# Reordering masks, state sums, sigmoids and loads at the end of a chunked scan, and three waits ahead of it

**Profiler page.** The page is one execution under the profiler, slowest core; times in us unless marked ns, Lnnn a source line. Parts: engine busy times, 40 slices in busy tenths (PEclk is TensorE's granted clock), DMA queues, the critical chain, the costliest instruction groups (busy, mean ns, idle before and its releaser), DMA issues.

```text
span 2083.2 us, 34891 instructions
## 1 busy us (share of the span) xinstructions
PE 1976.8 (95%) x14301; PEld 1891.5 (91%) x14301; DVE 985.2 (47%) x1943; ACT 764.5 (37%) x1644; POOL 242.4 (12%) x358
## 2 busy tenths in 40 slices
PE   6999999999989999999999899999999878989997
PEld 5999999999989999999999889668999878979997
DVE  6205676525465444443337684003555564454423
ACT  6223444223353333333655223115655622132202
POOL 1001112100101010112112100001221111100000
PEclk9999999999999999999999999999999888999998
DMA  8212233211112121212255784774546644464422
GB/s 263 68 44 63 63 94 94 85 49 51 40 29 69 39 71 39 89 45 90 89 170 198 238 263 146 251 247 132 161 159 195 199 144 152 141 199 145 132 84 106
DMA packets 175871, 257.18 MB, mean 123 GB/s; under 512 B 20262, under 2 KB 121446, under 8 KB 175686
## 3 DMA queue, kind: packets, MB, share of 16 engines
q1 hardware_dynamic: 153456, 187.97, 28.8%
q0 software_dynamic: 22256, 66.98, 9.5%
HBM read 188.13 MB, written 66.76 MB: 122 GB/s over the span
## 4 chain that ended last, share of the span: by engine, by line
PE 85%; DMA 4%; DVE 4%; ACT 4%; issue 2%; SPq 0%; POOL 0%; DVEq 0%; ACTq 0%; POOLq 0%
PE bank L2405 21%; PE bank L2406 21%; PE bank L2407 21%; PE bank L2605 3%; PE bank L2578 2%; PE bank L2561 2%; PE bank L2709 2%; PE bank L2819 1%; PE bank L2539 1%; PE bank L2642 1%; PE bank L2503 1%; PE bank L2504 1%; PE bank L2596 1%; PE bank L2863 1%; PE bank L2827 1%
## 5 line engine op out<-in xcount | busy, mean ns | idle before, releaser
L2405 PE MATMUL bank<-hT_hi,w_hi 128*128 128x352 f32 x1536 | 515.9, 336 | 15.3 <-DVE acc L2250 5.6
L2407 PE MATMUL bank<-hT_hi,w_lo 128*128 128x352 f32 x1536 | 504.1, 328 | 0.0
L2406 PE MATMUL bank<-hT_lo,w_hi 128*128 128x352 f32 x1536 | 503.7, 328 | 0.0
L2405 PE MATMUL bank<-w_hi,hT_hi 128*128 128x256 f32 x1560 | 454.8, 292 | 0.0
L2406 PE MATMUL bank<-w_lo,hT_hi 128*128 128x256 f32 x1560 | 442.7, 284 | 0.0
L2407 PE MATMUL bank<-w_hi,hT_lo 128*128 128x256 f32 x1560 | 442.0, 283 | 0.0
L2405 PEld LDWEIGHTS bank<-hT_hi,w_hi 128*128 128x128 f32 x1536 | 296.5, 193 | 29.3 <-issue 8.6
L2407 PEld LDWEIGHTS bank<-w_hi,hT_lo 128*128 128x128 f32 x1560 | 297.8, 191 | 0.4
L2406 PEld LDWEIGHTS bank<-hT_lo,w_hi 128*128 128x128 f32 x1536 | 297.6, 194 | 0.6
L2405 PEld LDWEIGHTS bank<-w_hi,hT_hi 128*128 128x128 f32 x1560 | 297.0, 190 | 1.1
L2406 PEld LDWEIGHTS bank<-w_lo,hT_hi 128*128 128x128 f32 x1560 | 297.0, 190 | 1.0
(11 more groups left out here) (435 smaller groups left out, 2942.5 us busy)
## 6 DMA issues: line engine op xcount, KB each, us to landing
w_raw<-in_w_in SPq DMA_DIRECT2D x96, 512.0 KB, 5.0
kvring<-in_cache_win_kv SPq DMA_DIRECT2D x98, 256.0 KB, 4.6
feat_T<-fstage POOLq DMA_DIRECT2D x40, 528.0 KB, 4.2
fstage<-feat_T SPq DMA_DIRECT2D x16, 528.0 KB, 4.4
xc<-feat_T SPq DMA_DIRECT2D x8, 1024.0 KB, 5.8
sums<-sum_T SPq DMA_DIRECT2D x32, 256.0 KB, 4.6
o_rows<-obuf POOLq DMA_DIRECT2D x48, 132.0 KB, 2.0
mo<-o_rows SPq DMA_DIRECT2D x24, 264.0 KB, 3.1
```

Source lines behind the costliest of these rows:

```text
L2405: pe.matmul(out, xh(k), wh(k), start=(k == 0), stop=False)
L2406: pe.matmul(out, xh(k), wl(k), start=False, stop=False)
L2407: ins = pe.matmul(out, xl(k), wh(k), start=False, stop=(k == nk - 1))
```

**Old kernel.**

| | before |
|---|---|
| median of 3 runs | 2081.29 us (2080.51 to 2082.31) |
| profiled execution | 2084.93 us, span 2083.2 us |
| PE (TensorE) busy | 1976.8 us, 95% |
| DVE (VectorE) busy | 985.2 us, 47% |
| ACT (ScalarE) busy | 764.5 us, 37% |
| POOL (GpSimd) busy | 242.4 us, 12% |
| chain of waits | PE 85%, DMA 4%, DVE 4%, ACT 4%, issue 2% |

**Task.**

```python
h = _rmsnorm(x, norm_in_w)
u = h @ w_in
z_ssd, xbc, dt_raw, qkv, z_att, q_mem, z_mem, gate_raw = _split_in(u)
y_ssd, new_conv, new_ssm = _ssd_branch(z_ssd, xbc, dt_raw, ...)   # chunked scan, 128 tokens a chunk
...                                                               # y_att: dilated attention, y_mem: attention to 256 rows
gates = jax.nn.sigmoid(gate_raw).reshape(b, t, N_BRANCHES, D_MODEL)
merged = (gates[:, :, 0] * (y_ssd @ w_br_ssd) + gates[:, :, 1] * (y_att @ w_br_att)
          + gates[:, :, 2] * (y_mem @ w_br_mem))
y = _rmsnorm(x + merged @ w_out, norm_f_w)
```

```python
cb = jnp.einsum('bclgn,bcsgn->bclsg', cm, bm)
y_diag = jnp.einsum('bclsg,bclsge,bcsgep->bclgep', cb, lmat, xdt)
st = jnp.einsum('bclgn,bclge,bclgep->bcgepn', bm, decay_out, xdt)
...
y_off = jnp.einsum('bclgn,bcgepn,bclge->bclgep', cm, prev, jnp.exp(acs))
```

**Change tried.** It is an edit of the order, with the semaphore counts that go with it; arithmetic and traffic stay the same. At the scan's end the splits of the attention output move behind the last masks but one, the state's first half is summed ahead of y for the last two chunks, two weights' low halves, one gate's sigmoid and two gate loads move, and the loads for "p2" wait for the store of their own parity alone. Ahead of that, the norm weight's load counts on a semaphore of its own, the spare copies of "perm" become a step in front of the last "pv", and low halves that fell among the keys' turns go some steps later.

```diff
@@ plan()
             if h == 0 and g in PASS_AT:
                 sched.insert(len(sched) - 1, ("perm", PASS_AT[g]))
+                last_pv = max(i for i, s in enumerate(sched) if s[0] == "pv")
+                sched.append(sched.pop(last_pv))
+                sched.insert(last_pv - 1, ("spare", PASS_AT[g]))
...
-    behind(("feat", g, 1, 1), 0, [("ya", 3), ("ya", 4)])
-    behind(("feat", g, 1, 2), 0, [("yal", 6), ("ya", 5)])
-    behind(("ssd", NB - 2, 1), 0, [("p1g", 0, 0), ("yal", 7), ("ya", 6), ("p1g", 0, 1)])
-    behind(("ssd", NB - 2, 2), 0, [("ya", 7), ("yal", 8)])
-    behind(("p1", g + 1, 0, 0, 0), 0, [("ya", 8), ("low", g)])
+    behind(("ssd", NB - 2, 2), 0, [("ya", 3), ("ya", 4), ("low", g), ("ya", 5), ("yal", 6), ("yal", 7), ("p1g", 0, 0), ("p1g", 0, 1)])
+    behind(("ssd", NB - 2, 3), 0, [("ya", 6), ("yal", 8), ("ya", 7)])
+    behind(("p1", g + 1, 0, 0, 2), 0, [("ya", 8)])
+    behind(("ssd", NB - 1, 4), 0, [("low", g + 1)])
+    behind(("ssd_sy",), 0, [("p1s", 5, 1)])
+    behind(("p1", g + 4, 0, 0, 2), 0, [("low", g + 3)])
+    sched.remove(("p1g", 6, 1))
+    sched.insert(sched.index(("ybl", 0)), ("p1g", 6, 1))
...
         later = [k for k in range(i + 1, min(i + 16, len(sched))) if sched[k][0] == "pv" and units[sched[k][1]][0] == "att" or sched[k][0] == "ssd" and sched[k][2] == 3]
+        keys = [k for k in range(i + 1, min(i + 40, len(sched))) if sched[k][0] == "skey"]
+        if keys and keys[0] < i + 4:
+            later = keys[5:6]
+        if sched[i - 1][0] == "perm":
+            later = later[1:]
@@ SyncE
-                        sp.dma_start(normw[:, 1, :], io["norm_in_w"].partition_broadcast(P)).then_inc(s_x[2], 16)
+                        sp.dma_start(normw[:, 1, :], io["norm_in_w"].partition_broadcast(P)).then_inc(s_par, 16)
...
                     if ft == 0:
                         sp.wait_ge(s_yal, max(yb_done(1, N_YA), yb_done(2, N_YA)))
-                        for i in range(2):
-                            sp.wait_ge(s_p1st[i], 16 * KT8 // 2)
                     else:
                         sp.wait_ge(s_m, 3 * ft)
+                    sp.wait_ge(s_p1st[ft % 2], 16 * (ft // 2 + 1))
@@ ScalarE
-                    act.wait_ge(s_x[i % NXIN], 16 * (i // NXIN + 1) + 16 * (i % NXIN == 2))
+                    act.wait_ge(s_x[i % NXIN], 16 * (i // NXIN + 1))
...
+                elif s[0] == "spare":
+                    act.wait_ge(s_fst[0], feat_done_stores(stored_feats[s] + 1))
+                    act.wait_ge(s_hlo, 2 * n_norm)
+                    link(act.activation(fwide[:, 0, :], hTw[:, 0, :].bitcast(F32), ACT.Copy))
                 elif s[0] == "perm":
                     act.wait_ge(s_pj, proj_before[s])
-                    for j in range(2):
-                        act.wait_ge(s_fst[j], feat_done_stores(stored_feats[s] + 1 - j))
-                    if s[1] == 0:
-                        act.wait_ge(s_hlo, 2 * n_norm)
-                    link(act.activation(fwide[:, 0, :], hTw[:, 0, :].bitcast(F32), ACT.Copy))
...
-                elif s[0] == "p1" and s[4] == 0:
-                    ft = chunks[s[1]][1] + s[2]
+                elif s[0] == "p1s" or s[0] == "p1" and s[4] == 0:
+                    ft, br = (s[1], s[2]) if s[0] == "p1s" else (chunks[s[1]][1] + s[2], s[3])
+                    if s[0] == "p1" and ("p1s", ft, br) in sched:
+                        continue
...
@@ VectorE
+                    if i == 2:
+                        dve.wait_ge(s_par, 16)
...
+                elif s[0] == "spare":
+                    dve.wait_ge(s_fst[1], feat_done_stores(stored_feats[s]))
+                    link(dve.tensor_copy(fstage[:, 1, :], hTl[:, 0, :].bitcast(F32)))
                 elif s[0] == "perm":
                     dve.wait_ge(s_pj, proj_before[s])
-                    for j in range(2):
-                        dve.wait_ge(s_fst[j], feat_done_stores(stored_feats[s] + 1 - j))
-                    link(dve.tensor_copy(fstage[:, 1, :], hTl[:, 0, :].bitcast(F32)))
...
+                        if NB - 2 <= c < NB:
+                            next_state(0)
                         for i in range(2):
                             ins = dve.tensor_tensor(yo[0:m, 512 * i:512 * i + 512].rearrange("p (h d) -> p h d", h=8),
...
-                        if c < NB:
+                        if c < NB - 2:
                             next_state(0)
```

More of the change, by code:

```diff
@@ L1593, in _ @@
                 elif s[0] == "dt_w":
-                    act.wait_ge(s_par, 32)
+                    act.wait_ge(s_par, 48)
                     act.activation(wdt[:, :, 0, :], wdt_raw[:, :, :], ACT.Copy).then_inc(s_dte, 1)
@@ L1827, in _ @@
                     act.activation(yoT[:, :, :], bank[7][:, 0:KT8 * NS].rearrange("p (i n) -> p i n", i=KT8), ACT.Copy).then_inc(s_ec, 1)
-                elif s[0] == "p1" and s[4] == 0:
-                    ft = chunks[s[1]][1] + s[2]
-                    act.wait_ge(s_g1[s[3]], 16 * (ft + 1))
-                    if FT_GATE + 8 * (s[3] + 1) + ft in raw_gates:
-                        act.activation(gate1[:, s[3], :], gate1[:, s[3], :], ACT.Sigmoid).then_inc(s_gs, 1)
+                elif s[0] == "p1s" or s[0] == "p1" and s[4] == 0:
+                    ft, br = (s[1], s[2]) if s[0] == "p1s" else (chunks[s[1]][1] + s[2], s[3])
+                    if s[0] == "p1" and ("p1s", ft, br) in sched:
+                        continue
+                    act.wait_ge(s_g1[br], 16 * (ft + 1))
+                    if FT_GATE + 8 * (br + 1) + ft in raw_gates:
+                        act.activation(gate1[:, br, :], gate1[:, br, :], ACT.Sigmoid).then_inc(s_gs, 1)
                 elif s[0] == "tail":
@@ L2323, in _, with next_state @@
                             dve.wait_ge(s_sq, n_norm + c)
+                        def next_state(i):
+                            if i == 0:
+                                dve.wait_ge(s_pool, 2 * c + 2)
+                            dve.wait_ge(s_ds, 2 * c + i + 1)
+                            dve.tensor_tensor(state[:, 512 * i:512 * i + 512], state[:, 512 * i:512 * i + 512],
+                                              bank[6][:, :], ALU.add).then_inc(s_dsn, 1)
+                        if NB - 2 <= c < NB:
+                            next_state(0)
                         for i in range(2):
@@ L2359, in _ @@
                         if c == 0:
-                            dve.wait_ge(s_par, 48)
+                            dve.wait_ge(s_par, 64)
                         dve.scalar_tensor_tensor(yy[0:m, :], yy[0:m, :], r, ssdw[0:m, :], ALU.mult, ALU.mult).then_inc(s_xn, 1)
@@ L2388, in _ @@
                         dve.wait_ge(s_rstd, n_norm + NB + 1 + t + 1)
-                        dve.wait_ge(s_par, 64)
+                        dve.wait_ge(s_par, 80)
                         dve.scalar_tensor_tensor(orows[0:m, t, :], orows[0:m, t, :], r, normf[0:m, :], ALU.mult, ALU.mult).then_inc(s_xn, 1)
```

**Estimate beforehand.** TensorE, busy for 95% of the span, was taken to bound the kernel. Scan's end 21 us less 5 us of new waits, 5 us ahead of it and 4 us of clock made 25 us, rounded to 22: 2059 us, range 2043 to 2076.

**Outcome.** Change in run time: -0.7%.

| | before | after |
|---|---|---|
| median of 7 runs | 2082.58 us (2080.51 to 2087.2) | 2069.43 us (2059.99 to 2072.63) |
| ratio to before, 95% interval | | 0.993 [0.9917, 0.9943] |
| profiled execution | 2084.93 us, span 2083.2 us | 2071.95 us, span 2070.2 us |
| PE busy | 1976.8 us, 95% | 1969.1 us, 95% |

The account below looks back on a forecast made before the run.

Parts of the forecast that it names:

- the scan's end: From 1610 us on: 21 us of TensorE's waits go, about 5 us come back, 4 us of clock are won.
- the keys: Ahead of the scan's end: moving the keys' low halves wins 1 us.
- the front: Ahead of the scan's end: 2 us from first normalised rows, 2 us from regrouped copies, 1 us from keys' low halves; 5 us.
- The wait for the first rows: Ahead of the scan's end: 17.3 us for the first normalised rows, mostly the first loads themselves; 2 us go.
- the wait for the regrouped input: Ahead of the scan's end: TensorE's 4.8 us wait for the regrouped copies loses about 2 us.
- less about 5 us that come back as new waits: At the scan's end: of the 21 us of waits won, about 5 us return as new waits.
- The masks' wait: At the scan's end: of 7.3 us behind attention-output low halves about 5 us go; first merge products may take some back.
- fstage: At the scan's end: a 5.3 us wait; with those for acc and yraw 15.2 us, of which 8 us go.
- the state sum: At the scan's end: 11.6 us of waits; with the sum in front for the last two chunks about 8 us go.
- the waits for acc: At the scan's end: 5.6 us; with fstage and yraw 15.2 us, of which 8 us go.
- yraw: At the scan's end: a 4.3 us wait; with those for acc and fstage 15.2 us, of which 8 us go.
- The clock: At the scan's end: clock 0.88 costs about 25 us over 0.98; fewer gaps return 4 us of it.

**Why the prediction held in its range and was wrong in its parts.**

The prediction was 2059 us, 22 us faster (a sum of 25 us, rounded down), mostly from the scan's end; 13.15 us were measured, and 2069.43 us lies inside the range of 2043 to 2076 us. The direction holds. The split does not: most of the gain came from in front of the scan's end. That the sum still came within range is in part luck: the end was given 15 us too much, the front 6 to 10 us too little. The reason given, that gaps of TensorE behind VectorE and ScalarE close and clock comes back, holds for the keys' stage; at the end the gaps moved and did not shrink.

- **The main cause.** In the stage that turns the cached keys, the low halves of two weights, which VectorE makes from ScalarE's high halves, now go six of the stage's steps later. That edit alone took 7.5 us off the kernel before (ratio 0.9964 [0.9953, 0.9976]), about half of the whole. The prediction gave this term 1 us. TensorE waits there for softT, which VectorE makes at each step. A low half that stood in the list before its high half was ready held VectorE for 2.77 us of idling and 2.29 us of work, and TensorE waited 3.3 us for the next softT. Going later ended that: the waits for softT fell from 9.9 to 3.9 us, and TensorE's 92 matrix products around the place took 14.2 instead of 20.0 us, at a granted clock of 0.88 instead of 0.74. The step that failed was pricing the keys at 1 us without looking at the 9.9 us that the table of TensorE's waits held for softT. How much of the 7.5 us this edit brings inside the whole change was not measured by taking it out; over the 1000 matrix products that hold most of the stage (8500 to 9500 of 14301, counted in order) the seven traces with it are 4.9 to 10.3 us quicker than the two without.
- **The front as a whole** was given 5 us; without the new order at the end it measured 11.0 us and 15.2 us less than before, in two comparisons. What spare copies and norm weight share beside the keys' 7.5 us was not separated by a run. Ahead of most of the keys' stage, at product 8500, the six traces with them are 2.7 to 6.0 us ahead of the kernel before, the two others without them 0.4 and 2.0 us, so that the 4 us given to both together can be right. The wait for the first rows fell from 17.3 to 16.4 us, but the longest of these waits is 11.4 to 13.4 us in the six traces where the norm weight has its own count and 11.9 to 13.2 us in the three where it has not; the wait for the regrouped input fell from 4.8 to 4.0 us. Each was given 2 us.
- **The scan's end** was given 20 us: 21 us of waits, 5 us of them back, 4 us of clock. Alone it measured 5.0 us (0.9976 [0.9962, 0.9991]). The step that failed is "less about 5 us that come back as new waits": nearly all came back. TensorE's waits there sum to 40.2 us before and 39.7 us after. The masks' wait did go (7.3 to 0.4 us), and so did that for fstage (5.3 to 0.6 us). Two waits took their place:
  - 10.9 us for ScalarE's copies of the turned y (yst). Ahead of them ScalarE waits for a gate's load on which it does nothing, and the change had put that load behind two loads of the attention output, where it stood behind one (whether that place matters was not tested). In the kernel before, the copies came no sooner:

    ```profile
    1661.20 1.07 ACT L1811 ACTIVATE yst<-bank 128x512 f32<-128x512 f32 x2
    ```

    against 1652.52 us after, where TensorE is 8.4 us ahead. But there the masks' wait covered them, and TensorE waited only 0.4 us for them. With ScalarE's wait taken out of the changed kernel, TensorE's wait fell to 3.8 us and the kernel to 2062.47 us (ratio to before 0.9889 against 0.993).
  - 9.0 us for the state sum. It stands ahead of y's passes now, as foreseen, and the last chunk's wait fell from 7.6 to 1.9 us. For the chunk before it the wait rose from 3.7 to 9.0 us: the last low half of the attention output still stands in front of the sum, and the change had moved it behind the masks, so that it comes late. With the two exchanged, 9.0 became at most 1.9 us.
- **No change** came in the waits for acc (5.6 and 5.7 us) and yraw (4.3 and 4.0 us), of which the prediction took a share. The load of the sums in front of yraw goes out 18 us sooner, of which 13 us are the lead won by then, but takes 4.8 us longer (before, then after):

  ```profile
  1875.77 4.39 DMA acc<-acc_T
  1857.52 9.16 DMA acc<-acc_T
  ```

  It now goes out 2.7 us behind two weight loads and not 8.3 us behind them. That these hold it up is likely, but no run shows it.

- **The clock** was given 4 us at the end (of 25 us that the low clock was said to cost there; by the same rows it is 26 us, and nothing hangs on it). For the same products TensorE was busy 381.7 us before and 377.3 us after, while its idle time stayed at 40.4 and 40.3 us. With the new end alone it was busy for 373.0 us; there the 300 us from 1610 us ran at 0.91, against 0.88 before and 0.89 after. So what the end won, 4.4 us of busy time, is about what the clock was given; but that the clock alone made it is not shown, since 0.88 to 0.89 over 260 us of products gives at most 3 us. Why the products ran faster with as much idle time as before stays open.

That ScalarE and VectorE stand behind a step that waits, whatever comes after it, is in line with what the Trainium skill says on the page "Perfetto Trace Analysis", section "Tensor Engine Instruction (MATMUL, LD_WEIGHTS)": these engines take their instructions strictly first in, first out. The traces agree, with 7.50 us of ScalarE and 6.93 us of VectorE spent idle in front of work that went ahead as soon as the step before it was moved or its wait taken out.

**What to carry to other kernels.**

Where several engines walk one list, a step that is moved drags along its waits on every engine; before moving it, list what each engine waits for in that step and what stands behind it, and drop waits on data that the engine does not touch. A wait that disappears uncovers the next one, so the sum of a stage's waits, and not one row, tells what a new order is worth. Price every row of the table of waits that the change touches, short ones included: nine waits for softT of at most 3.3 us were worth more here than the 7.3 us row at the end, which went without making the stage's waits fewer.

**What the runs showed of the hardware.**

Short gaps went with a lower clock beside their own length. In the keys' stage, around a wait of 3.3 us, 92 products took 20.0 us at a mean granted clock of 0.74; with that wait gone the same products took 14.2 us at 0.88 (the edit alone) and 13.3 us at 1.00 (the changed kernel). The fall did not go from the stage altogether: over its 1000 products the clock was 0.93 before, 0.95 with the edit alone and 0.94 in the changed kernel. The trace's record of the clock steps between two levels, full speed and half, so a mean such as 0.74 is a share of time at each.

A load that goes out sooner need not land as much sooner. The load of the sums in front of the scan's products took 7.7 to 9.5 us in the five traces with the new end, where it goes out right behind two weight loads, and 4.4 to 4.7 us in the four with the old one; TensorE's wait for what it feeds stayed (4.0 against 4.3 us).

The same changed kernel ran from 2059.99 to 2072.63 us, with a mean granted clock of 0.979 in the fastest run and 0.972 to 0.973 in the three slowest.
